# One 512-column product for U's high part in the joint steps of a two-layer hybrid encoder kernel

### What is the reference?

```python
def _peer(h, wq, keys, u_tab, v_tab):
    ...                                    # top 16 per head -> expert, gate
    def block(args):
        hx, ex, gx = args
        u = jnp.take(u_tab, ex, axis=0)
        act = jax.nn.gelu(jnp.einsum('thkd,td->thk', u, hx), approximate=False) * gx
        vv = jnp.take(v_tab, ex, axis=0)
        return jnp.einsum('thk,thkd->td', act, vv)
```

### Which lines change?

`hTh` and `hTl` become the two halves of one tile `hT`. In the joint steps (`second`), `hidden` makes one product of U's high part with both halves, 512 columns, into the whole of a PSUM bank, and adds low x high on its first half: 16 products in the place of 24. VectorE adds the bank's two halves into GA (`sum_hidden`), and ScalarE's Gelu works in place on GA (`gelu_sum`) in the place of reading PSUM. ScalarE's order in a step changes too: the Gelu stands behind the second cast, and both wait for `h_summed`.

```diff
--- before.py
+++ after.py
@@ -145,8 +145,8 @@
 
 
         xres = place("xres", 0, [TB, D])
-        hTh = place("hTh", 2048, [KT, SEQ], F32R)
-        hTl = place("hTl", 4096, [KT, SEQ], F32R)
+        hT = place("hT", 2048, [2, KT, SEQ], F32R)
+        hTh, hTl = hT[:, 0], hT[:, 1]
         ring = place("ring", 6144, [RING, SLABW])
         cst = place("cst", 14336, [NCONST])
         gate_sum = place("gate_sum", 16016, [WIDTHS[1], GROUP])
@@ -279,8 +279,8 @@
             sem(n) for n in ("sqk_ready", "kss_ps", "kss_max", "knorm", "rn_ps", "csum_ready", "decay_ready"))
         rk_ready, bonus_ps, bonus_ready, bkt_ready, tok_ps, tok_ready = (
             sem(n) for n in ("rk_ready", "bonus_ps", "bonus_ready", "bkt_ready", "tok_ps", "tok_ready"))
-        prod_ps, prod_ready, prod_raw, kprod_ready, m_ps, xm_ready, px_ready, xpt_ps, x_ps, x_made, xs_ps, xs_made = (
-            sem(n) for n in ("prod_ps", "prod_ready", "prod_raw", "kprod_ready", "m_ps", "xm_ready", "px_ready", "xpt_ps", "x_ps", "x_made", "xs_ps", "xs_made"))
+        h_summed, prod_ps, prod_ready, prod_raw, kprod_ready, m_ps, xm_ready, px_ready, xpt_ps, x_ps, x_made, xs_ps, xs_made = (
+            sem(n) for n in ("h_summed", "prod_ps", "prod_ready", "prod_raw", "kprod_ready", "m_ps", "xm_ready", "px_ready", "xpt_ps", "x_ps", "x_made", "xs_ps", "xs_made"))
         rhs_ps, rhs_ready, sa_ps, sa_ready, y_ps, y_ready, st_ps, st_ready, wend_ready = (
             sem(n) for n in ("rhs_ps", "rhs_ready", "sa_ps", "sa_ready", "y_ps", "y_ready", "st_ps", "st_ready", "wend_ready"))
         yc_ready, ysq_ready, yv_ready, ystd, yn_ready, yT_ps, yg_ready, yTr_hi, yTr_ready = (
@@ -727,13 +727,18 @@
                 split_w(0, 0, 0, 0)
 
 
+                def gelu_sum(s):
+
+                    act.activation(GA[:, bass.ds(s, 1)], GA[:, bass.ds(s, 1)], ACT.Gelu).then_inc(ga_ready, 1)
+
                 def step(i, j, s, spreading=True):
 
                     act.wait_ge(w_lo, NSUB * L + 1 + s)
                     split_uv(i, j + 2, 0)
-                    gelu(s, j)
                     split_w(s + 1, s + 1, j + 1, C_UV + 2 * s - 1)
+                    act.wait_ge(h_summed, JOINT * L + 1 + s)
                     split_uv(i, j + 2, 1)
+                    gelu_sum(s)
                     if spreading:
                         repeat(s + (NGROUPS + 2), (s + 2) % NGROUPS if isinstance(s, int) else s + 2, j % 2)
 
@@ -744,8 +749,8 @@
                     step(s // RING, s % RING, s, s < NGROUPS)
                 for s in range(JOINT - 2, JOINT):
                     act.wait_ge(w_lo, NSUB * L + 1 + s)
-                    act.wait_ge(part_used, c0[L] + C_UV + 2 * s + 1)
-                    gelu(s, s)
+                    act.wait_ge(h_summed, JOINT * L + 1 + s)
+                    gelu_sum(s)
                     if s + 1 == STARTS[1]:
                         act.wait_ge(gated, NGROUPS * (NQ * L + 2))
                     split_w(s + 1, s + 1, s + 1, C_UV + 2 * s - 1)
@@ -1224,13 +1229,21 @@
                 split_uv(0, 0, 1)
                 split_w(0, 0, 0)
 
+                def sum_hidden(s, j):
+
+                    dve.tensor_reduce(GA[:, bass.ds(s, 1)].rearrange("p a b -> p (a b)"), PS[:, 6 + j % 2].rearrange("p (q i) -> p i q", q=2),
+                                      AX.X, ALU.add).then_inc(h_summed, 1)
+
                 def step(s, j, group, chunk, last=False):
 
                     one_hots(s + (NGROUPS + 1), (j + 1) % 2, chunk + last)
                     split_uv(s + 1, j + 1, 0)
                     sum_gates(s + NGROUPS, j % 2)
                     split_uv(s + 1, j + 1, 1)
+                    dve.wait_ge(part_used, c0[L] + (C_UV + 1) + 2 * s)
+                    dve.wait_ge(w_lo, NSUB * L + 1 + s)
                     apply_gates(s + NGROUPS, group, j % 2, chunk)
+                    sum_hidden(s, j)
                     split_w(s + 1, s + 1, j + 1)
 
                 dve.wait_ge(ga_ready, NSUB * L + STARTS[2])
@@ -1241,9 +1254,15 @@
                     step(s, s % RING, s, 1, s == NGROUPS - 1)
                 for s in range(NGROUPS, JOINT - 1):
                     split_uv(s + 1, s % RING + 1, 0)
+                    dve.wait_ge(part_used, c0[L] + (C_UV + 1) + 2 * s)
+                    dve.wait_ge(w_lo, NSUB * L + 1 + s)
                     split_uv(s + 1, s % RING + 1, 1)
+                    sum_hidden(s, s)
                     split_w(s + 1, s + 1, s + 1)
+                dve.wait_ge(part_used, c0[L] + (C_UV + 1) + 2 * (JOINT - 1))
+                dve.wait_ge(w_lo, NSUB * L + JOINT)
                 split_vv(0, 0)
+                sum_hidden(JOINT - 1, JOINT - 1)
                 split_w(JOINT, JOINT, JOINT)
                 dve.wait_ge(ga_ready, NSUB * (L + 1))
 
@@ -1686,6 +1705,17 @@
                     if L or not isinstance(e, int) or e > 1:
                         pe.wait_ge(ga_ready, NSUB * L - 1 + e)
                     b, n = (c0[L] + b) % DEEP, 0
+                    if second:
+                        for k in range(KT):
+                            ks = slice(k * P, (k + 1) * P)
+                            if k:
+                                mm(PS[:, 6 + j % 2, 0:SEQ], low[:, b, ks], hTh[:, k], start=False, stop=False, skip_group_check=True)
+                            ins = mm(PS[:, 6 + j % 2].rearrange("p (a b) -> p a b", a=2), high[:, b, ks], hT[:, :, k],
+                                     start=k == 0, stop=k == KT - 1, skip_group_check=True)
+                            if k == 0:
+                                mm(PS[:, 6 + j % 2, 0:SEQ], low[:, b, ks], hTh[:, k], start=False, stop=False, skip_group_check=True)
+                        ins.then_inc(part_used, 1)
+                        return
                     for k in range(KT):
                         ks = slice(k * P, (k + 1) * P)
                         for u, h in ((high, hTh), (high, hTl), (low, hTh)):
```

### What does the profiler show before the change?

The page is one execution under the profiler, slowest core; times in us unless marked ns, Lnnn a source line. Parts: engine busy times, 40 slices in busy tenths (PEclk is TensorE's granted clock), DMA queues, the critical chain, the costliest instruction groups (busy, mean ns, idle before and its releaser), DMA issues.

```text
span 2089.8 us, 47463 instructions
## 1 busy us (share of the span) xinstructions
PE 2045.5 (98%) x18465; PEld 1834.7 (88%) x18465; DVE 1531.0 (73%) x2862; ACT 1039.2 (50%) x1769; POOL 357.0 (17%) x164
## 2 busy tenths in 40 slices
PE   8999999999999999999999899999999999999997
PEld 7988999999888987788798789999988889878886
DVE  5765897698888559955576658957988884698555
ACT  5644445444455445545555454454444554454454
POOL 0002799100000000000000037990000000000000
PEclk9999999999999999999999999999999999999999
DMA  7213445444544544455432134444444555444552
GB/s 268 93 59 113 151 168 190 166 161 162 180 172 172 198 174 161 168 191 192 159 143 101 43 133 154 178 181 162 161 162 181 172 172 198 170 160 174 194 189 89
DMA packets 46609, 334.91 MB, mean 160 GB/s; under 512 B 5168, under 2 KB 5296, under 8 KB 6320
## 3 DMA queue, kind: packets, MB, share of 16 engines
q1 hardware_dynamic: 46512, 333.61, 44.4%
HBM read 332.54 MB, written 1.05 MB: 160 GB/s over the span
## 4 chain that ended last, share of the span: by engine, by line
PE 83%; POOL 7%; issue 5%; DVE 2%; ACT 1%; DMA 1%; SPq 0%; POOLq 0%; ACTq 0%; DVEq 0%
PE PS L1720 34%; PE PS L1692 26%; PE PS L1336 8%; POOL low L430 7%; PE PS L1352 3%; PE PS L1709 3%; PE PS L1567 1%; PE PS L1540 1%; PE PS L1706 1%; DMA praw<-in_p_t 1%; PE PS L1589 1%; PE PS L1385 1%; PE PS L1436 1%; PE PS L1473 0%; PE PS L1494 0%
## 5 line engine op out<-in xcount | busy, mean ns | idle before, releaser
L650 ACT CAST high<-ring 128x1024 fp32r<-128x1024 f32 x512 | 536.5, 1048 | 533.8 <-PE PS L1692 416.8
L1692 PE MATMUL PS<-hTh,high 128*128 128x256 f32 x2048 | 588.2, 287 | 8.2 <-POOL low L430 4.9
L1692 PE MATMUL PS<-hTl,high 128*128 128x256 f32 x2048 | 577.0, 282 | 0.0
L1692 PE MATMUL PS<-hTh,low 128*128 128x256 f32 x2048 | 576.6, 282 | 0.0
L1101 DVE TENSOR_TENSOR low<-ring,high 128x1024 fp32r<-128x1024 f32 x416 | 505.5, 1216 | 27.5 <-ACT high L650 18.5
L1692 PEld LDWEIGHTS PS<-hTh,high 128*128 128x128 f32 x2048 | 385.9, 188 | 11.4 <-issue 5.6
L1692 PEld LDWEIGHTS PS<-hTl,high 128*128 128x128 f32 x2048 | 385.8, 188 | 1.3
L1692 PEld LDWEIGHTS PS<-hTh,low 128*128 128x128 f32 x2048 | 385.5, 188 | 0.0
L1720 PE MATMUL PS<-high,WH 128*128 128x512 f32 x1024 | 322.9, 396 | 0.0
L1720 PE MATMUL PS<-low,WH 128*128 128x512 f32 x1024 | 317.4, 391 | 0.0
L1720 PE MATMUL PS<-high,WL 128*128 128x512 f32 x1024 | 315.6, 389 | 0.0
(11 more groups left out here) (271 smaller groups left out, 2731.9 us busy)
## 6 DMA issues: line engine op xcount, KB each, us to landing
ring<-in_peer_slabs SPq DMA_DIRECT2D x256, 1024.0 KB, 4.8
ring<-in_w_slabs SPq DMA_DIRECT2D x58, 1024.0 KB, 4.9
xres<-in_x SPq DMA_DIRECT2D x2, 512.0 KB, 4.6
out<-obuf SPq DMA_DIRECT2D x2, 512.0 KB, 2.6
cst<-in_consts SPq DMA_DIRECT2D x1, 680.0 KB, 10.7
praw<-in_p_t SPq DMA_DIRECT2D x1, 512.0 KB, 15.2
gfin<-in_g_final SPq DMA_DIRECT2D x1, 512.0 KB, 5.7
vec<-in_vecs SPq DMA_DIRECT2D x1, 356.0 KB, 7.7
```

The source lines that it names most:

```text
L650: act.copy(high[:, (c0[L] + j) % DEEP], ring[:, place, half * D:(half + 1) * D]).then_inc(part_hi, 1)
L1692: ins = mm(PS[:, 6 + j % 2, 0:SEQ], u[:, b, ks], h[:, k], start=n == 0, stop=n == 3 * KT - 1)
```

### How fast was the old version?

| | |
|---|---|
| time, median of 3 runs | 2091.98 us (2091.51 to 2092.48) |
| the profiled execution: its own time, its span | 2091.92 us, 2089.8 us |
| TensorE matmuls busy | 2045.5 us, 98% of the span |
| VectorE, ScalarE busy | 1531.0 us (73%), 1039.2 us (50%) |
| granted TensorE clock | 0.998 |
| chain that ended last | TensorE 83%, GpSimd 7%, issue 5%, VectorE 2% |
| one joint step of the first layer, with one-hots (TensorE's first product at 641.94, then at 647.85 us) | 5.91 us |
| one joint step without (VectorE's WL at 738.62, then at 744.26 us) | 5.64 us |
| busy from 560 to 700 us | TensorE 140.00 of 140.00 us, VectorE 109.10, ScalarE 69.93 |

### What was predicted before the run?

TensorE bounds the joint steps before; with the change a VectorE-ScalarE loop sets the one-hot steps. +49 us for two layers, less 2 us, is +47, rounded to +45: 2137 us, range 2120 to 2151.

### What happened to the run time?

The edit cost 2.6% of the run time.

The changed kernel takes 2145.97 us (median of 5 runs, 2145.41 to 2148.16); the kernel before took 2091.98 us beside it. The ratio is 1.0259, with a 95% interval of 1.0248 to 1.027: slower by 54 us.

A forecast was written before the change was run, and what follows sets the result against it.

The forecast's parts named there:

- closed loop: In the 32 one-hot steps of each layer, VectorE and ScalarE wait for each other; this sets the step, +0.86 us.
- TensorE bounds the joint steps before, and the wide product saves 0.07 us a step: Joint steps: TensorE never waits; hidden falls from 2.85 to 2.78 us, so steps could take 5.84 and 5.57 us.
- VectorE's capacity: Rival in the follow-ups, one-hot steps: 0.68 us more work in in-order VectorE lengthens the step; no chance given.
- The loop's length, 6.77 us: One-hot steps: one_hots to apply_gates 4.44, sum 0.6, cast 0.96, Gelu 0.3, repeats to one_hots 0.42, wait's passing 0.05 us.
- the wait's passing: Term of the one-hot steps' loop between VectorE and ScalarE: time for a wait to pass, put at 0.05 us.
- 31 steps a layer at +0.86 us, less 2 us of lead, make 24.5 us: One-hot steps: 26.5 us a layer, less some 2 us VectorE and ScalarE are ahead of TensorE at entry; two layers +49 us.
- The 16 steps a layer without one-hots have no loop and give 0.07 us each: Joint steps without one-hots: cast, low part and sum take about 3 us; 32 x 0.07 gives back 2 us.
- Net +45 us forecast: Whole kernel: +49 us less 2 us is +47, rounded down to +45 as some waits may overlap.
- The strongest way to no loss: Joint steps: one_hots run ahead by a buffer, TensorE stays the bound, 2085 us; chance of faster 0.06, within 0.2% 0.03.

### Why was the prediction right, and which terms were off?

The main cause of the 54 us is a closed loop of waits between VectorE and ScalarE, new with the change. In the 32 joint steps of each layer that make one-hots, VectorE's one-hots wait for ScalarE's repeats of the step before; the change puts these behind a cast and a Gelu that wait for VectorE's sum of that same step. The loop takes 6.89 us a step, where TensorE with the wide product needs 5.86 and took 5.91 before. With the repeats alone moved ahead of the wait, and all else of the change kept, the kernel took 2087.75 us beside 2093.82 us of the kernel before, measured again: the loss was gone.

- **TensorE bounds the joint steps before, and the wide product saves 0.07 us a step (5.84 us with one-hots, 5.57 without): nearly right.** With the wide product alone, without VectorE's sum and with ScalarE's old order, the steps took 5.86 and 5.57 us, down from 5.91 and 5.64, and the kernel 2085.87 beside 2093.82 us. By the steps that is 64 x 0.05 + 32 x 0.07 = 5.4 us; the ratio gives 7.7 us (interval 5 to 11). A product of 512 columns and one of 256 take 0.35 us together in that kernel's rows, 8 pairs 2.8 us, against 24 x 0.119 = 2.85 before. The Trainium skill, page "TensorE: Matmul & The Clock Gate", section "Back-to-back issue gap", gives N / 2.4 + 2.5 ns as the gap of an isolated product on a warm engine; for 256 and 512 columns that is 109 and 216 ns, by which an estimate of the saving would be 0.02 us a step. The trace of the kernel before shows 119 ns, and for 512 columns 228 to 229 ns (12 products in 2.74 us), so two products of 256 columns cost some 9 ns more than one of 512. The measured saving of 0.05 to 0.07 us is larger than the estimate, and it decides.
- **VectorE and ScalarE wait for each other in a closed loop, and it sets the step: right.** Both waits stand in the trace: ScalarE's cast waits 3.97 us for the sum, VectorE 1.52 us for the repeats, from the fourth step on. VectorE's capacity was not the reason: with the repeats ahead of the wait, its 0.68 us sum stayed and TensorE was busy 140 of 140 us. The product was not the reason either: with two narrow products in its place, and all else of the change kept, the step was as long (6.88 us) and the kernel took 2153.4 us.
- **The loop's length, 6.77 us: 0.12 short, and the mis-sized term is the wait's passing, put at 0.05 us and measured at 0.17.** The parts were 5.04 (one-hots to the sum's end), 0.05 (the wait's passing), 0.96 (cast), 0.30 (Gelu), 0.42 (repeats to one-hots). Measured: 5.03, 0.17, 0.95, 0.32, 0.42. The sum ends at 645.68 and the cast starts at 645.85; this cast stands behind three waits on ScalarE, of which the sum's is the first. That Gelu's place counts in full was shown by moving it behind the repeats: 6.58 us a step, and 2130.84 us for the kernel in the place of the change's 2145.97.
- **31 steps a layer at +0.86 us, less 2 us of lead, make 24.5 us: too little; the measured values are 29.2 and 28.3 us.** The lead was there: the first three steps of the layer ran at 5.87 us before TensorE had to wait. The 29 steps from the fourth on were longer by 1.01 us each in the first layer and by 0.98 in the second. The 0.12 us of the wait makes 3.5 us a layer of the difference. In the first layer every fourth step also took 6.98 us and not 6.89; why was not tried.
- **The 16 steps a layer without one-hots have no loop and give 0.07 us each: right** (5.64 to 5.57 us), but for the first, which was 0.13 us longer. What the forecast left out is the end of the joint stage: there about 1 us a layer is lost (28.4 us behind at the last joint step, 47, of the first layer, 29.4 further on in the next stage). Some 0.6 us of it falls in the two steps behind step 47, where VectorE still has the last sum to make and TensorE waits 0.16 us for its low part of the activations; the rest was not taken apart.
- **Net +45 us forecast, +54 measured.** The steps with one-hots lose 57.5 us in the two layers (29.2 and 28.3), those without give 1.6 back, and the two stage ends cost 2. Between the two joint stages 3.6 us came back (29.4 to 25.8 us behind) in code that the change does not touch. Some 1.6 us of this lie where, in the profiled run of the kernel before, the granted clock stood at 0.50, the level of 1.2 GHz, from about 1131.5 to 1135 us. TensorE was busy all the time in the 11 us ahead of it. In the profiled run of the changed kernel the granted clock was 1.00 at the same place (1148 to 1248 us in 4 us windows). Why the clock fell, and where the other 2 us come from, is open. These 3.6 us are luck for the forecast: they hid part of what the loop was underestimated by. The rounding of the forecast's sum from +47 down to +45, as some waits might overlap, went the wrong way.
- **The strongest way to no loss, that one_hots could run ahead by a buffer: it did not.** The one-hots have two buffers, but the order of ScalarE's instructions holds the repeats back: one_hots waited 1.52 us for them in every step of the loop, and not at all in the rows read of the kernel with the repeats moved ahead.

### What carries over to other kernels?

A wait that is added to an in-order engine delays all that stands behind it, also what another engine needs first. Write down, for each new wait, what the waiting engine does next for the engine that it waits for, and add up the time round the loop: if that is over the step of the bound engine, the loop is the new bound, however idle both engines look. Then put what the other engine waits for ahead of the new wait; here that turned 54 us of loss into 6 us of gain.

### What did the runs show of the hardware that was not expected?

- From the end of VectorE's sum to the start of ScalarE's cast, which stands behind three waits, it took 0.17 us (645.68 to 645.85). From the end of ScalarE's repeats to the start of VectorE's one-hots, which wait for the repeats alone to come, it took 0.03 us (640.62 to 640.65). Which part of the 0.17 us belongs to the number of waits, and which to the sum's read of PSUM, was not tried.
- In the changed kernel TensorE stood still for 0.70 us in front of `hidden` in each step, 14 of 140 us in all, and its granted clock stayed at 1.00, the level of 2.4 GHz.
- In the kernel with the wide product alone, a pair of 512 and 256 columns starts every 0.35 us. Joining two products of one weight saved 0.05 to 0.07 us in the 8 pairs of a step, some 7 to 8 ns a pair.
